# A two-layer decoder trunk: the loops over layers, token blocks and heads written out in line

### What is the reference?

```python
DEPTH = 2; SEQ = 256; D_MODEL = 1024; PEER_HEADS = 8; PEER_TOPK = 16; PEER_BLOCK = 128

for l in range(DEPTH):
    x = x + merged @ w_out[l]                                  # attention, pooling and gating branches
    x = x + memory_cross_attention(rmsnorm(x, g_cross[l]), rmsnorm(mem, g_mem[l]), w_xq[l], w_xkv[l], w_xo[l])
    x = x + peer_ffn(rmsnorm(x, g_ffn[l]), w_pq[l], sub_keys[l], peer_u[l], peer_v[l])
return rmsnorm(x, g_final)

# inside peer_ffn, for each block of 128 tokens; ib are 8 heads x 16 chosen experts per token
def blk(args):
    xb, ib, gb = args
    ub = peer_u[ib]
    a = jax.nn.gelu(jnp.einsum('td,ted->te', xb, ub), approximate=False)
    vb = peer_v[ib]
    return jnp.einsum('te,ted->td', a * gb, vb)
```

### What does the change do?

Every `Fori` on every engine becomes a Python `range`. The loop variable is then a number, so that addresses and the values of waits are constants in the instructions. Operands that were taken by a dynamic slice become plain slices. Waits, their order and the work are the same. The inner loops stand inside the loop over layers, so that their body, two heads, is now in the program 16 times instead of once. The core of the diff; each engine's function has the same replacements:

```diff
-            with e.Fori(0, L) as l:
+            for l in range(L):
...
-                    e.dma_start(panels[:, k % PSLOTS, :], stream[ds(l * PANELS + k, 1)]
-                                .rearrange("a p n -> p (a n)")).then_inc(panel_in[k % PSLOTS], 16)
+                    e.dma_start(panels[:, k % PSLOTS, :], stream[l * PANELS + k]).then_inc(panel_in[k % PSLOTS], 16)
...
-                with e.Fori(0, NB) as b:
+                for b in range(NB):
...
-                    with e.Fori(0, HEADS // 2) as hh:
+                    for hh in range(HEADS // 2):
...
-                e.tensor_copy(head_sc[:, :, :], scores[:, ds(i, 1), :].rearrange("p a (h n) -> p (a h) n", h=2))
+                e.tensor_copy(head_sc[:, :, :], scores[:, i, :].rearrange("p (h n) -> p h n", h=2))
...
-                    e.tensor_copy(x_now.unsqueeze(1), xn[:, ds(1 - b, 1), :])
+                    e.tensor_copy(x_now, xn[:, 1 - b, :])
...
-                    e.tensor_tensor(x[:, ds(b, 1), :], x[:, ds(b, 1), :], pair[:, :].unsqueeze(1), ALU.add)
+                    e.tensor_tensor(x[:, b, :], x[:, b, :], pair[:, :], ALU.add)
```

More of the change, by code:

```diff
@@ L31 @@
 AX = mybir.AxisListType.X
-ds = bass.ds
 P = 128
@@ L353, in load_params @@
             def load_params(l, a, b, landed):
-                e.dma_start(params[:, a:b], params_in[ds(l, 1), :, a:b].rearrange("a p n -> p (a n)")) \
+                e.dma_start(params[:, a:b], params_in[l, :, a:b]) \
                     .then_inc(landed, 16)
-            with e.Fori(0, L) as l:
+            for l in range(L):
                 e.wait_ge(params_free, l + 1)
@@ L366, in _ @@
                     if k == 0:
[L368 to L371, removed]
+                        e.dma_start(panels[:, 0, 0:PANEL // 2], stream[l * PANELS, :, 0:PANEL // 2]).then_inc(half_panel_in, 16)
+                        e.dma_start(panels[:, 0, PANEL // 2:PANEL], stream[l * PANELS, :, PANEL // 2:PANEL]).then_inc(panel_in[0], 16)
                         continue
-                    e.dma_start(panels[:, k % PSLOTS, :], stream[ds(l * PANELS + k, 1)]
-                                .rearrange("a p n -> p (a n)")).then_inc(panel_in[k % PSLOTS], 16)
+                    e.dma_start(panels[:, k % PSLOTS, :], stream[l * PANELS + k]).then_inc(panel_in[k % PSLOTS], 16)
                     if k == 1:
@@ L377, in _ @@
                     if k == V_PANEL:
-                        e.dma_start(keys, keys_in[ds(l, 1)].rearrange("a p n -> p (a n)")).then_inc(keys_in_s, 16)
+                        e.dma_start(keys, keys_in[l]).then_inc(keys_in_s, 16)
                     if k == BRANCH_PANEL - 1:
@@ L1187, in _ @@
                 top_pairs_second(0)
-                e.tensor_copy(base[:, :], const("expert_base")[:, ds(l, 1)])
+                e.tensor_copy(base[:, :], const("expert_base")[:, l:l + 1])
                 rests(l, PQ_PANEL + 2, 4, 6)
```

### Where does the old version spend its time?

One profiled execution on the slowest core, in us unless ns is written; L12 is line 12 of the kernel. 1 busy time (PEld: TensorE's weight loads), 2 busy tenths in 40 slices (PEclk: granted clock), 3 DMA queues, 4 the chain that ended last, 5 costly groups with the idle time before them and its releaser, 6 DMA issues.

```text
span 2080.2 us, 25530 instructions
## 1 busy us (share of the span) xinstructions
PE 1712.8 (82%) x6336; PEld 1035.8 (50%) x6336; DVE 1407.8 (68%) x3153; ACT 906.2 (44%) x2237; POOL 640.2 (31%) x529
## 2 busy tenths in 40 slices
PE   8999999977777777777699999998777777777775
PEld 6887988732222232223277879886322322322222
DVE  5578646766766776776566785467677667767766
ACT  5565555433333334334355655454433333433332
POOL 0000000345454455555200000003454554545452
PEclk9999999999999999999999999999999999999999
DMA  7444443799999999999944435347999999999996
GB/s 277 163 182 162 165 180 127 279 422 422 422 422 422 409 414 422 422 422 422 414 158 166 173 143 204 131 154 301 421 422 422 422 422 400 423 422 422 422 422 282
DMA packets 85120, 670.99 MB, mean 323 GB/s; under 512 B 9904, under 2 KB 10032, under 8 KB 11312
## 3 DMA queue, kind: packets, MB, share of 16 engines
q0 software_dynamic: 73728, 536.90, 62.3%
q1 hardware_dynamic: 11168, 132.12, 17.1%
q10 hardware_dynamic: 144, 0.98, 0.1%
HBM read 668.92 MB, written 1.05 MB: 322 GB/s over the span
## 4 chain that ended last, share of the span: by engine, by line
PE 42%; DMA 32%; DVE 12%; issue 7%; ACT 4%; DVEq 2%; ACTq 1%; POOL 1%; POOLq 0%; PEldq 0%; SPq 0%
DMA arena<-experts,expert 31%; PE pair L709 8%; DVE arena L1215 7%; PE mm L441 7%; PE mm L444 7%; PE mm L445 7%; PE mm L467 3%; PE mm L471 3%; PE mm L472 3%; ACT arena L1534 1%; DVE top_ix L849 1%; POOL arena L1569 1%; ACT weight L1528 1%; PE mm L659 1%; PE pair L637 1%
## 5 line engine op out<-in xcount | busy, mean ns | idle before, releaser
L709 PE MATMUL pair<-arena 128*128 128x512 f32 x2048 | 950.6, 610 | 317.5 <-ACT arena L1534 317.2
L1215 DVE CUSTOM_DVE_ANT_0 arena<-arena 128x1024 f32<-128x1024 f32 x512 | 627.7, 1226 | 338.3 <-DMA arena<-experts,expert 300.7
L1569 POOL DMA_INDIRECT arena<-experts,expert x512 | 627.3, 1225 | 708.0 <-PE pair L709 553.7
L709 PEld LDWEIGHTS pair<-arena 128*128 128x128 f32 x2048 | 373.0, 191 | 893.7 <-ACT arena L1534 516.7
L736 DVE TENSOR_TENSOR w_lo<-panels,w_hi 128x512 fp32r<-128x512 f32 x464 | 313.0, 690 | 199.0 <-ACT w_hi L1280 195.4
L1280 ACT ACTIVATE w_hi<-panels 128x512 fp32r<-128x512 f32 x464 | 290.2, 631 | 277.1 <-PE mm L441 203.8
L1524 ACT ACTIVATE gelu<-dots 128x2 f32<-128x2 f32 x256 | 52.1, 204 | 741.5 <-DVE dots L1215 741.4
L1546 POOL TENSOR_TENSOR rstd<-var,half 128x2 f32<-128x2 f32 (+2 forms) x13 | 12.8, 982 | 724.2 <-DVE var L728 448.1
L441 PE MATMUL mm<-w_hi,act_hi 128*128 128x512 f32 x512 | 204.2, 399 | 0.0
L444 PE MATMUL mm<-w_lo,act_hi 128*128 128x512 f32 x512 | 201.3, 393 | 0.0
L445 PE MATMUL mm<-w_hi,act_lo 128*128 128x512 f32 x512 | 201.2, 393 | 0.0
(11 more groups left out here) (177 smaller groups left out, 1540.8 us busy)
## 6 DMA issues: line engine op xcount, KB each, us to landing
panels<-stream SPq DMA_DIRECT2D x56, 2048.0 KB, 7.7
arena<-experts,expert POOLq DMA_INDIRECT x512, 12.0
panels<-stream SPq DMA_DIRECT2D x4, 1024.0 KB, 6.8
params<-params_in SPq DMA_DIRECT2D x2, 1728.0 KB, 17.9
arena<-mem_in SPq DMA_DIRECT2D x2, 1024.0 KB, 9.8
arena<-keys_in SPq DMA_DIRECT2D x2, 1024.0 KB, 9.7
x<-x_in SPq DMA_DIRECT2D x1, 1024.0 KB, 5.3
out<-xn SPq DMA_DIRECT2D x2, 512.0 KB, 2.7
```

The costliest lines, as they stand in the source:

```text
L709: ins = e.matmul(pair[:, h * BW:(h + 1) * BW], diag[:, j % SLOTS, :], tiles[j % SLOTS][:, D + h * BW:D + (h + 1) * BW], start=False, stop= ...
L1215: ins = e.tensor_tensor_reduce(products, x_now, tiles[j % SLOTS][:, 0:D], 1.0, 0.0, ALU.mult, ALU.add, dots[:, s, j:j + 1])
L1569: e.indirect_dma_start(tiles[j % SLOTS], None, experts, bass.IndirectOffsetOnAxis(expert[:, s, j:j + 1], 0)) \
```

### How long did it take before?

| | before |
| --- | --- |
| median of 3 executions | 2082.53 us |
| profiled execution, its own span | 2080.2 us |
| PE busy | 1712.8 us (82%) |
| DVE, ACT, POOL busy | 1407.8, 906.2, 640.2 us |
| instructions in the profile | 25530 |
| granted TensorE clock, all slices | 0.9 or more |
| gathers of expert tiles (queue q0) | 536.90 MB, 62.3% of 16 engines' span |
| instruction queues q8 and q14 | 0.66 MB in 40 packets and 0.33 MB in 40 packets |
| the same two, 410 to 700 us | 4 packets |
| chain that ended last | PE 42%, DMA 32%, DVE 12%, issue 7%, ACT 4% |

### What did the forecast say?

It took TensorE to bound the projections and the DMA engines the expert stage. From 2082.5 us it took off 5, 1.6 and 3 and added 1.5 for code: 2074.4, predicted as 2075 us, range 2063 to 2089.

### Did it help?

The kernel needs nearly the same time, 0.46% more.

The kernel with all loops written out takes 2091.78 us in the median of 13 executions (2086.22 to 2096.88); the kernel before takes 2082.34 us in 13 (2077.79 to 2089.2). The ratio is 1.0046, with a 95% interval of 1.0033 to 1.0058: slower by 9.4 us, and less than the 0.5% from which the prediction counts it as slower. The profiled executions have spans of 2080.2 us before and 2087.9 us after, 7.7 us apart.

A forecast was written before the change was run, and what follows sets the result against it.

The forecast's parts named there:

- The limits of the stages: Whole kernel: TensorE bounds the projections, DMA engines the expert stage at 421 GB/s, where slack mostly hides jumps and register arithmetic.
- The jump at the turn between the layers: Turn to layer 1: VectorE's 6.1 us between residual add and square is only the loop's jump and following code; 5 us gained.
- The change of token block: Around the token block change, twice in the kernel: DMA rate 398 instead of 421 GB/s; 0.8 us gained each, 1.6 together.
- Shorter hand-overs of the projections by constant waits: Projections, PE idle for 9 us in 335: constant waits shorten hand-overs, 1.5 us gained per layer, 3 together.
- The longer code: Expert stage, four halves: about 0.64 MB of instructions that loops mostly spared, at 421 GB/s, 1.5 us lost.
- The way to the other side: Expert stage: fetches behind tiles stall TensorE or GpSimd, DMA runs dry; 32 us added, near 2106; slower by over 0.5%: 0.08.

### Why was the prediction wrong?

The prediction was 2075 us with 0.08 for slower by over 0.5%; measured are 2091.8 us against 2082.3, outside its range of 2063 to 2089. The main cause is that the code of the expert blocks, now written out, has to be fetched over DMA engines that the gathers keep full: the four blocks became 16.2 us longer, where 1.5 us had been put for all added code. In the two profiles the start of layer 0 is 2.6 us longer, the blocks 16.2 longer, the turn between the layers with the projections of layer 1 10.8 shorter and the end 0.3 shorter, 7.7 us in all; the prediction had 8.1 us less.

**The limits of the stages (projections bound by TensorE, experts by the DMA engines): right.** With a DMA share of 1.01 in the expert stage after as before, no other engine became the limit. The conclusion drawn from it was only half right: that slack hides what happens in the expert stage fits the jumps (no block became shorter when the layers and token blocks alone were written out) and not what uses the DMA engines.

**The jump at the turn between the layers, taken as 5 us: right mechanism, half the size.** From the residual add to the first gather of layer 1 it took 380.6 us before and 369.8 after, 10.8 us less. VectorE's idle time at the jump went from 6.11 to 0.26 us, and the first matmul of the projections starts 5.7 us sooner after the add. The rest fits the clock. In the 17 us after the add the granted clock was 0.70 before and 1.00 after. TensorE had been idle for 4.0 and 4.5 us around its transposes before, and is so for 1.3 and 1.5 us after. The lower level, 1.2 GHz, then lasted until 1048 us, while the projections were already running with a matmul each 0.43 us instead of 0.23; the ten or so matmuls until then cost 2 us. Later in the projections of layer 1 the kernel before has three stretches of 3.4 us at that level and the kernel after one. The prediction looked at the idle time alone. The Trainium skill, Runtime: NRT & Kernel Launch, says under Instruction fetch mechanics that a branch out of the two pages at hand forces a fetch before execution goes on. The 6.11 us at the loop's end in which VectorE waited for nothing that the profile shows, gone without the jump, agree with it, though no run separates the fetch from the rest of the jump.

**The change of token block, taken as 1.6 us of gain: nothing.** With layers and token blocks written out and the loop over head pairs kept, the blocks are 335.4 and 320.3 us in layer 0, before the change 335.6 and 320.3. What lowers the DMA rate at that moment was not measured by itself.

**Shorter hand-overs of the projections by constant waits, taken as 3 us: not seen.** Between 60 and 395 us TensorE was busy for 326.2 us before and 325.7 after. Layer 0 has its first gather at 377.0 us before, 379.6 after, and 376.1 to 380.9 in the other runs.

**The longer code, 1.5 us: the step that failed.** The prediction divided the bytes of added code, 0.64 MB, by the full rate of 421 GB/s. The volume was near: 18 packets of 16 KB and 49 of 8 KB, 0.70 MB, counted in the four blocks, where the kernel before had 0.14. The price was not. The division spreads the bytes over 16 engines. A fetch comes as packets of 0.3 to 1.3 us, each of which takes the time of one engine; the gathers keep all 16 full, and a gather ends only with its last engine. The four blocks became 16.2 us longer, ten times the estimate. This is the main cause of the outcome. That it is the length of the code, the runs show from both sides. With only the head-pair loops put back the blocks were 1311.7 us against 1310.6 before and 1326.9 with all written out, and the kernel took 2073.8 us, 0.9957 of before (0.9936 to 0.9977). With the head pairs written out and the layer loop kept, all waits still on registers, the blocks took 1327.8 us and the kernel 2101.3. That a packet on one engine costs so much beside the gathers, two more runs show: with looped code and 64 single-row loads of 16 KB added among the gathers, which bring no more code to fetch, the blocks grew by 32.1 us, where the same bytes in 16 rows each added 9.8. So the step from length to packets is shown by a stand-in and not by the fetches themselves. The written-out kernels bear its mark: over the last 16 gathers of a block 2.1 to 2.4 tiles are under way in the mean with all loops written out, 1.9 to 2.0 with the single-row loads, and 3.0 to 3.5 before, though a gather takes no less time to land (a median of 12.3 to 12.8 us, 12.3 to 13.0 and 12.0). So most engines' parts of a gather come early and a few late. A share that comes from engines waiting for code isn't excluded; the idle time of VectorE and GpSimd before their work on the tiles, apart from waits for gathers and for TensorE, didn't grow (37.6 to 31.8 us and 154.3 to 146.5).

The same section of the Trainium skill calls the crossing of a 16 KiB boundary "mostly hidden" and gives runtime control flow as expensive, so that kernels prefer full unrolling. The first agrees with the projections, where 29 instruction packets came in 335 us at a DMA share of 0.45 and TensorE was busy for 326 us; in the expert blocks, at a share of 1.01, the measurement differs and decides: 54 more packets, 16.2 us, 0.30 us each.

**The way to the other side** was named as fetches that queue behind expert tiles and hold TensorE or GpSimd until the DMA engines run dry, 32 us more and ending near 2106. By the runs it came mainly the other way round: the tiles were late by the fetches, and at half that price. That the total was off by 17 us and not more is luck: the turn gave 5.8 us more than was put for it and hid a part of the blocks' loss.

### What carries over to other kernels?

Write out a loop where its jump is on the path and the DMA engines have room; keep it a loop where the gathers fill the DMA engines and the looped body needs few fetches (22 packets in the four blocks here, against 67 written out). Here layers and token blocks written out and head pairs looped is faster than either form, 2073.8 us against 2082.3 and 2091.8 (0.9957 against 1.0046 of before). Where all 16 DMA engines are full, price a further transfer by its time on its busiest engine, not by its bytes over the full rate; and where a wait before a TensorE stretch goes away, look at the granted clock of the stretch behind it too.

### What did the runs show of the hardware?

- A single-row load of 16 KB among the gathers was one packet of 0.62 us and made the stage 0.50 us longer; the same 16 KB in 16 rows were packets of 0.05 us and cost 0.15 us. A packet of 16 KB of code took about 1.05 us in the same traffic.
- The stage of the gathers is regular: 39.63 to 39.91 us for each head of 16 tiles in 23 of 24 intervals of the kernel before that don't touch the start or the end of a block.
- What the written-out code cost hardly shows in the rate or the share of all 16 (420 and 419 GB/s instead of 421, share 1.01 in both); it shows in the length of the block (+3.3 and +4.0 us) and in fewer tiles under way at its end (2.3 in the mean over the last 16 gathers instead of 3.1 and 3.4, layer 0).
- The stretch over the turn followed the time at the lower clock: 369.1, 369.3 and 369.8 us with 3.4 us of it, 373.5 with 13.7, 380.2 and 380.6 with 20.5 (the last two with the jump of the layer loop).
